# Four row buffers for u and seven for v, in place of five and six

## The diff under test

The buffer `a_rstd` moves from the u buffers to the v buffers. Eleven row buffers remain in all: four for u and seven for v in the turns before the last two, and all eleven for v in those. UW is gone, as all u buffers now also hold weights of the first projection; VW = 6 is the number of v buffers inside `v_all`. The index arithmetic of `v_place` is adapted to 7, as 768 gathers are not a multiple of it.

```diff
-UR, UW, VR, RING, RINGS = 5, 4, 6, 4, 8
+UR, VW, VR, RING, RINGS = 4, 6, 7, 4, 8
@@ v_place
-    i, k = (m - alone) % (VR + UR), (m - alone) // (VR + UR) + 1
-    return i, (alone // VR + k if i < VR else k)
+    i, k = (m - alone) % (VR + UR), (m - alone) // (VR + UR)
+    return ((alone + i) % VR, (alone + i) // VR + k + 1) if i < VR else (i, k + 1)
@@ trunk
-        u = [*(buf(f"e_u{i}", [P, D]) for i in range(UW)), a_rstd]
-        v_all = buf("e_v", [P, VR, D])
-        v = [v_all[:, i, :] for i in range(VR)] + [u[i][:, :] for i in range(UR)]
+        u = [buf(f"e_u{i}", [P, D]) for i in range(UR)]
+        v_all = buf("e_v", [P, VW, D])
+        v = [*(v_all[:, i, :] for i in range(VW)), a_rstd[:, :], *(u[i][:, :] for i in range(UR))]
@@ gather_u
                 if m >= UR:
                     pool.wait_ge(s_dot, m - UR + 1)
-                elif m >= UW:
-                    pool.wait_ge(s_bT, BLOCKS * KT)
```

More of the change, by code:

```diff
@@ L369, in trunk @@
         late = flat_q[:, blocks_at:blocks_at + KT * BEHIND_T].rearrange("p (k t) -> p k t", k=KT)
-        w_a = [u[i][:, :].rearrange("p (k c) -> p k c", k=KT) for i in range(UW)]
+        w_a = [u[i][:, :].rearrange("p (k c) -> p k c", k=KT) for i in range(UR)]
         w_b = [v[3 + i].rearrange("p (k c) -> p k c", k=KT) for i in range(2)]
@@ L425, in trunk @@
         s_late, s_lin = sem("b_late_tokens_stored"), [sem(f"b_late_tokens_in{i}") for i in range(PIECES)]
-        s_aw, s_am = [sem(f"a_w_in{i}") for i in range(UW)], sem("a_column_tile_in_psum")
+        s_aw, s_am = [sem(f"a_w_in{i}") for i in range(UR)], sem("a_column_tile_in_psum")
         s_af, s_adz = [sem(f"a_psum_pair_free{i}") for i in range(2)], sem("a_z_difference")
@@ L587, in ahead_w @@
             def ahead_w(m):
-                if m >= UW:
-                    sp.wait_ge(s_am, m - UW + 1)
-                sp.dma_start(w_a[m % UW], io["w_in"][column(m)]).then_inc(s_aw[m % UW], 16)
+                if m >= UR:
+                    sp.wait_ge(s_am, m - UR + 1)
+                sp.dma_start(w_a[m % UR], io["w_in"][column(m)]).then_inc(s_aw[m % UR], 16)
             def ahead_store(m):
@@ L627, in _ @@
             sp.dma_start(vec[:, :], io["vec"]).then_inc(s_vec, 16)
-            for m in range(UW):
+            for m in range(UR):
                 ahead_w(m)
@@ L648, in _ @@
                         sp.dma_start(dram["xn"], late).then_inc(s_late, 16)
-                    if m + UW < COL_TILES:
-                        ahead_w(m + UW)
+                    if m + UR < COL_TILES:
+                        ahead_w(m + UR)
                 for s in front_slots(p):
@@ L1122, in ahead_product @@
                 if h == 0:
-                    pe.wait_ge(s_aw[m % UW], 16 * (m // UW + 1))
+                    pe.wait_ge(s_aw[m % UR], 16 * (m // UR + 1))
                     if m >= 2:
@@ L1128, in ahead_product @@
                         pe.wait_ge(s_aT, k + 1)
-                    last = pe.matmul(out, w_a[m % UW][:, k, :], ahead[:, k, :], start=(k == 0), stop=(k == KT - 1))
+                    last = pe.matmul(out, w_a[m % UR][:, k, :], ahead[:, k, :], start=(k == 0), stop=(k == KT - 1))
                 if h == 1:
```

## What the kernel has to compute

```python
u = jnp.take(u_tab, ib, axis=0)                               # (tokens, 128, 1024)
coef = gb * jax.nn.gelu(jnp.einsum('cd,ced->ce', xb, u), approximate=False)
return jnp.einsum('ce,ced->cd', coef, jnp.take(v_tab, ib, axis=0))
```

## The kernel as it stood

| | before |
|---|---|
| median of 3 runs | 3485.14 us (3478.87 to 3486.68) |
| profiled execution, its own time | 3486.78 us |
| span of the profile | 3484.3 us |
| TensorE (PE) busy | 2738.7 us, 79% |
| VectorE (DVE) busy | 2377.4 us, 68% |
| GpSimd (POOL) busy | 1974.4 us, 57% |
| DMA, mean over the span | 360 GB/s, 1253.76 MB |
| queue of the gathers | 1073.87 MB, 79.0% of 16 engines |

### Its profile

How to read it: one execution, slowest core, us unless ns; L and a number is a source line. 1 busy time by engine, 2 the same in 40 slices (tenths; PEclk the granted TensorE clock), 3 DMA queues, 4 the chain that set the end, 5 groups by cost and what they waited for, 6 DMA issues and landing times.

```text
span 3484.3 us, 41438 instructions
## 1 busy us (share of the span) xinstructions
PE 2738.7 (79%) x15264; PEld 1235.6 (35%) x15264; DVE 2377.4 (68%) x6063; ACT 526.1 (15%) x1165; POOL 1974.4 (57%) x2093
## 2 busy tenths in 40 slices
PE   9988998898867786778667867786777778778887
PEld 7765665565523332333233313331333112111212
DVE  3549788978798779876987798769875667620000
ACT  3222221311211001110111011101110111110001
POOL 0003334333467676767676767666766667757663
PEclk9999999899978887888798868886888778789999
DMA  5546889889899999999999999999999999999995
GB/s 195 186 147 229 291 315 342 297 283 329 314 397 408 405 398 409 408 398 399 409 409 400 400 409 408 398 393 409 408 404 399 410 409 410 409 387 382 400 378 212
DMA packets 381194, 1253.76 MB, mean 360 GB/s; under 512 B 40384, under 2 KB 76480, under 8 KB 380224
## 3 DMA queue, kind: packets, MB, share of 16 engines
q0 software_dynamic: 294912, 1073.87, 79.0%
q1 hardware_dynamic: 83776, 176.20, 14.3%
q10 hardware_dynamic: 2304, 1.05, 0.1%
HBM read 1221.47 MB, written 29.49 MB: 359 GB/s over the span
## 4 chain that ended last, share of the span: by engine, by line
DMA 33%; PE 17%; POOL 15%; DVE 10%; issue 7%; ACT 0%; SPq 0%; POOLq 0%; ACTq 0%; DVEq 0%
DMA e_u<-in_u_tab,e_idx 13%; DMA e_v<-in_v_tab,e_idxT 11%; POOL e_v L778 7%; PE e_acc L1085 6%; DMA e_a_rstd<-in_u_tab,e_idx 6%; POOL e_u L761 5%; DVE e_u L1924 3%; PE e_acc L1155 3%; PE e_pd L983 3%; PE e_pd L1054 3%; DMA e_u<-in_v_tab,e_idxT 1%; POOL e_a_rstd L761 1%; DMA e_x<-h_after_experts 1%; DVE e_a_rstd L1924 1%; DVE e_gbc L1659 1%
## 5 line engine op out<-in xcount | busy, mean ns | idle before, releaser
L1085 PE MATMUL e_acc<-e_v,e_wd 128*32 128x512 f32 x3636 | 1121.7, 733 | 473.5 <-DMA e_v<-in_v_tab,e_idxT 459.5
L761 POOL DMA_INDIRECT e_u<-in_u_tab,e_idx x820 | 793.0, 967 | 917.3 <-DVE e_dots L1924 511.4
L1924 DVE CUSTOM_DVE_ANT_0 e_u<-e_u,e_c 128x1024 f32<-128x1024 f32 x820 | 996.3, 1215 | 380.1 <-DMA e_u<-in_u_tab,e_idx 370.4
L778 POOL DMA_INDIRECT e_v<-in_v_tab,e_idxT x909 | 867.4, 954 | 335.1 <-issue 222.9
L1085 PEld LDWEIGHTS e_acc<-e_v,e_wd 128*32 128x32 f32 x3636 | 148.3, 117 | 1119.5 <-DMA e_v<-in_v_tab,e_idxT 910.2
L1155 PE MATMUL e_acc<-e_v 128*128 128x384 f32 x1216 | 434.7, 501 | 20.2 <-DMA e_v<-in_w_in 10.3
L1924 DVE CUSTOM_DVE_ANT_0 e_a_rstd<-e_a_rstd,e_c 128x1024 f32<-128x1024 f32 x204 | 247.9, 1215 | 95.4 <-DMA e_a_rstd<-in_u_tab,e_idx 95.0
L1659 DVE SCALAR_TENSOR_TENSOR e_gbc<-e_hc,e_cw,e_gbc 128x128 f32<-128x128 f32 x960 | 309.4, 343 | 1.2
L1155 PEld LDWEIGHTS e_acc<-e_v 128*128 128x128 f32 x1216 | 225.0, 194 | 174.1 <-issue 28.6
L761 POOL DMA_INDIRECT e_a_rstd<-in_u_tab,e_idx x204 | 196.4, 963 | 145.2 <-DVE e_dots L1924 111.9
L803 PE MATMUL e_pd<-e_arena 64*64 64x64 f32 x3584 | 149.8, 233 | 52.7 <-DVE e_arena L1562 38.9
(11 more groups left out here) (266 smaller groups left out, 2693.6 us busy)
## 6 DMA issues: line engine op xcount, KB each, us to landing
e_v<-in_w_in SPq DMA_DIRECT2D x76, 512.0 KB, 6.0
e_u<-in_w_in SPq DMA_DIRECT2D x38, 512.0 KB, 3.7
e_v<-in_v_tab,e_idxT POOLq DMA_INDIRECT x909, 10.2
e_u<-in_u_tab,e_idx POOLq DMA_INDIRECT x820, 9.6
e_ring<-in_w_c SPq DMA_DIRECT2D x32, 256.0 KB, 11.5
e_zb<-in_w_c SPq DMA_DIRECT2D x32, 256.0 KB, 7.7
e_ring<-in_w_r SPq DMA_DIRECT2D x32, 256.0 KB, 6.7
e_zb<-in_w_r SPq DMA_DIRECT2D x32, 256.0 KB, 8.8
```

The source lines that it names most:

```text
L761: pool.indirect_dma_start(out=u[m % UR][:, :], out_offset=None, in_=io["u_tab"], in_offset=bass.IndirectOffsetOnAxis(ap=idx[n % 2][:, j:j ...
L778: pool.indirect_dma_start(out=v[i], out_offset=None, in_=io["v_tab"], in_offset=bass.IndirectOffsetOnAxis(ap=idxT[n % (LAG + 1)][:, k:k + ...
L1085: last = pe.matmul(acc[rows, cols], w[:, at_:at_ + 32], v[v_place(m)[0]][:, cols], start=(step == 0), stop=True, skip_group_check=True)
L1924: dve.tensor_tensor_reduce(u[m % UR][:, :], u[m % UR][:, :], c[:, :], 1.0, 0.0, ALU.mult, ALU.add, dots[n % 2][:, j:j + 1]).then_inc(s_dot, 1)
```

## Timing with the edit

Change in run time: +0.47%.

| | before | with the change |
|---|---|---|
| median | 3481.41 us (8 runs, 3478.87 to 3486.68) | 3497.36 us (8 runs, 3495.32 to 3503.34) |
| span of the profile | 3484.3 us | 3500.0 us |

The kernel became slower: the ratio is 1.0047, 95% interval 1.0036 to 1.0058, about 16 us. 3513 us was predicted, with a range of 3478 to 3560 us.

A forecast was written before the change was run, and what follows sets the result against it. The prediction took the kernel to be bound by its DMA engines from about 800 us on, with no bytes changed. Its terms, +22 us gathering both and +6 us with u alone, gave 3485 + 28 = 3513 us, range 3478 to 3560 us.

The forecast's parts named there:

- The direction: Whole kernel: slower, as u buffers are waited for 279 us and v buffers 77 us; slower by over 0.2% had chance 0.63.
- The term for u alone: From 290 to 830 us: the round of 6.4 + 1.2 us mostly fits four turns of 10.9 us; +6 us.
- each busy near 90%: From 290 to 830 us, with u alone: VectorE and TensorE are each busy near 90%.
- The term for the turns that gather both: From 830 to 3070 us: idle DMA time behind long VectorE slots, 1% of the stretch, +22 us.
- some 8: From 830 to 3070 us: with fewer gathers in flight, a u gather's landing time falls from 10.3 to some 8 us.
- The last two turns: Last two turns: they use eleven buffers as before, so their time stays.
- The way to the other side: Gathering both: seventh v buffer returns a third of 77 us waits, 3465 us; faster by over 0.2% had chance 0.2.

## Afterwards

### Why the time rose by 16 us and not by 28

**The cause.** The change takes one of five buffers from the gathers of u. In turns 0 and 1, where only u is gathered and the seventh v buffer has no use, this cost 13.8 of the 15.7 us that the profile shows. With the fifth buffer given back in those two turns alone, the kernel took 1.0006 (0.9994 to 1.0018) of the time before; with four buffers there and the old five and six after, it took 1.0033 (1.0023 to 1.0043). With three there it took 1.0181 (1.0161 to 1.0202).

**The direction.** The prediction said slower, as the buffer goes from the side that GpSimd waits for more (279 us for dot products) to the side it waits for less (77 us for sums), in a queue that issues both in one order. From 830 to 3070 us the waits for dot products rose to 333 us and those for sums fell to 42 us. The direction was right, but most of the loss did not lie where this argument looks for it: it is in the turns that gather u alone.

**The term for u alone was sized too small.** The prediction said that the round of a buffer, 6.4 us to landing and 1.2 us of dot product, mostly fits in four slots of 10.9 us, and gave +6 us to the time from 290 to 830 us. The stage with u alone lost 13.8 us. It lasts until 943.6 us, so part of it was counted with the turns that gather both: by 830 us VectorE had done 199 dot products before and 195 with the change, by an estimate some 10 us at 2.6 us each. The step that failed is the mean: 10.9 us is four times the mean slot. Slots were 2.8 us apart from 290 to 460 us, where four buffers lost nothing, and down to 1.4 us after the expert selection of the tile, where 48 dot products in 100 us became 44. In that stretch a gather took 7.1 us to land before the change, so the round was about 8.3 us: by this estimate five buffers can feed a slot of 1.7 us, four one of 2.1 us. The mean hid that the slots fall to either side of this, and that single landings took up to 10.2 us. Over the whole stage VectorE's waits for landings rose from 15.7 to 44.3 us, and its other waits fell from 69.8 to 57.6 us. (The prediction's "each busy near 90%" was 91% for TensorE and 86% for VectorE from 560 to 800 us.)

**The term for the turns that gather both was sized too large.** It was +22 us, from idle DMA time as 1% of the stretch. From the first gather of v to the last of u the kernel took 2131.3 us before and 2134.5 us with the change. This small difference is the sum of two effects, and the prediction's sum had only the first. Taking the fifth u buffer away in these turns and giving v nothing for it costs 8.6 us by the medians (3497.58 against 3506.19 us, both kernels with four u buffers in turns 0 and 1) and 12.7 us by this stage (2129.2 against 2141.9 us). The seventh v buffer then gives some 7 us back by the stage (2141.9 against 2134.5 us). The waits of GpSimd say the same, from 960 to 3070 us, where both kernels gather u and v. Before:

```profile
POOL e_u L761 <- DVE e_dots L1924: 184.1, 180, 9.5
...
POOL e_v L778 <- PE e_acc L1085: 76.9, 150, 3.0
POOL e_a_rstd L761 <- DVE e_dots L1924: 39.9, 46, 3.7
```

With the change:

```profile
POOL e_u L759 <- DVE e_dots L1922: 260.8, 251, 10.7
```

So the waits for dot products grew by 37 us and those for sums fell by 35 us, from 77 to 42. The landing time of a u gather from 830 to 3070 us fell from 10.3 to 8.2 us, "some 8" as the prediction said. The view by stretch before:

```profile
960.00:3070.00 2110.00, 1551.14 (x8874) 580.52 (x8876) 1630.53 (x4106) 268.94 (x608) 1457.37 (x1520) 0.82 1.02 404
```

With the change:

```profile
960.00:3070.00 2110.00, 1536.70 (x8856) 572.70 (x8856) 1635.69 (x4124) 274.19 (x616) 1458.52 (x1517) 0.82 1.02 404
```

404 GB/s at a share of 1.02 in both, where one GB/s is about 5 us of the stage. With four u buffers and six for v it was 402, with five and six and four u buffers only in turns 0 and 1 it was 405. For the exchange as a whole 3 to 7 us are left by the profiles of the kernels that differ in it. By the times alone that is not clear of zero: the kernel that has only this part of the change measured +0.06%, from -0.06% to +0.18%.

**The last two turns** were said to stay, with eleven buffers in both. The rest after the last gather of u took 409.4 us before and 406.0 us with the change; single executions of the other kernels, with the same eleven buffers, lie at 405 to 409 us, so no effect is shown.

**The way to the other side** was that the seventh v buffer returns a third of the 77 us of waits for sums, for 3465 us; a third of 77 is 26, which taken from 3485 gives 3459. With the fifth u buffer taken away and the seventh v buffer not given, the kernel took 1.0058 (1.0041 to 1.0075) of the time before, against 1.0047 (1.0036 to 1.0058) with it. The waits for sums fell from 61 to 42 us with the seventh buffer and the stage from 2141.9 to 2134.5 us, so it may give some 7 us; 20 to 26 us are not seen anywhere. Of the 77 us some 45 were the 0.3 us that any gather needs after the one before, in 150 gaps, so only about 32 us could be returned, and in the change about 4 are left.

That the sum, 28 us, is no further from 16 is luck: its two errors had opposite signs, +22 in place of +3, and +6 in place of +14.

**A page beside this.** The Trainium skill, page "DMA: Bandwidth & Descriptors", section "Bandwidth", gives 425 GB/s as measured for a transfer of 16 MB on one core. The 404 GB/s of the turns that gather both, with slices of the profile up to 412, lie under that. The section "Anatomy of one DMA" of the same page of the Trainium skill splits the time of one DMA issued from GpSimd into about 2.0 us fixed and the bytes over 436 GB/s, which for 512 KB is an estimate of 3.2 us. The shortest landing here was 4.0 us; how much of the medians of 6 to 10 us is time behind other transfers, no run separates.

### What to carry to other kernels

How many buffers a stream of transfers needs is read from the shortest slots of its user, in the turns where that stream runs alone and the engine that uses it has little else to do: buffers times slot length must exceed landing time and use. Where the DMA engines are nearly full, a buffer less mostly shortens the queue: here the fifth u buffer was worth about 9 us in some 2130, and most of that came back by giving it to the other stream. So the waits of the issuing engine there, some 260 us for dot products, are no measure of what can be won; take off first the gap that every issue has. A buffer that one stream can't use in some turns is best assigned by turn, as giving it back to u in turns 0 and 1 alone removed the loss within the measurement.

### What the runs showed that was not expected

Moving one of eleven buffers from u to v cut the median landing time of a u gather from 10.4 to 8.3 us, from 960 to 3070 us, at 404 GB/s in both. With four for u and six for v it was 8.3 us too, at 402 GB/s: it goes with the number of u buffers. And the cost of too few buffers is steep where the stream runs alone: against five buffers four cost 14 us over turns 0 and 1, three cost 58 us. Even there a late landing costs less than VectorE's wait for it: with three buffers that wait grew by 91 us, and VectorE's other waits shrank by 36.
